# Hybrid attention layer followed by a trunk layer: other steps for the modulation row operations of the attention blocks

## The edit

Units are counted from the start of the program, eight to a block; the step of unit u in its block is (u - 2) % 8 + 2, so `u % 8 == 7` is step 7 and `u % 8 == 2` is step 2. Before, the 80 pairs stood one to a step (with two steps left out) in units 13 to 94. After, no pair stands in a step 7, and each step 2 has two. Ten pairs move from a step 7 through the steps behind it: one pair each of steps 7, 8 and 9 moves one step on. Steps 3 to 6 keep theirs. The fetches follow the new places by the same rule.

```diff
     steps = EARLY_BLOCKS * KC
-    at = [13 + 82 * j // steps for j in range(steps)]
+    free = sorted([u for u in range(13, 95) if u % 8 != 7] + [u for u in range(13, 95) if u % 8 == 2])
+    at = [free[len(free) * j // steps] for j in range(steps)]
     for start, width in ((99, 12), (114, 13)):
```

## The computation

```python
hn = rmsnorm(x, norm_g)
proj = jnp.einsum('bsd,dc->bsc', hn, w_in)          # 256 x 2048 by 2048 x 12292
...
ya = forgetting_attention(qa, ka, to_heads(br[:, :, 0, 2]), f_logit)
yb = chunked_relpos_attention(qb, kb, to_heads(br[:, :, 1, 2]), rel_bias)
yc = stick_breaking_attention(to_heads(br[:, :, 2, 0]), to_heads(br[:, :, 2, 1]), to_heads(br[:, :, 2, 2]))
...
mod = (c_act @ w_mod + b_mod)[:, None, :]           # w_mod is 2048 x 12288
mod_c = (cc_act @ w_mod + b_mod)[None, None, :]
sh1, sc1, gt1, sh2, sc2, gt2 = jnp.split(mod, 6, axis=-1)
```

## The kernel as it stood

| | |
|---|---|
| time, median of 3 runs (2095.1 to 2095.63) | 2095.17 us |
| time of the profiled execution | 2095.09 us |
| its span | 2093.3 us |
| busy: TensorE matmul, weight load | 2057.0 us (98%), 1718.8 us (82%) |
| busy: VectorE, ScalarE, GpSimd | 1650.8 us (79%), 1051.5 us (50%), 124.2 us (6%) |
| in 50 to 325 us of the span: TensorE busy, VectorE busy | 269.98 us and 245.66 us of 275 us |
| granted clock of TensorE, mean over the span | 0.996 |

### One profiled run, no edit

The page is one execution under the profiler, slowest core; times in us unless marked ns, Lnnn a source line. Parts: engine busy times, 40 slices in busy tenths (PEclk is TensorE's granted clock), DMA queues, the critical chain, the costliest instruction groups (busy, mean ns, idle before and its releaser), DMA issues.

```text
span 2093.3 us, 27600 instructions
## 1 busy us (share of the span) xinstructions
PE 2057.0 (98%) x10210; PEld 1718.8 (82%) x10210; DVE 1650.8 (79%) x2456; ACT 1051.5 (50%) x1370; POOL 124.2 (6%) x187
## 2 busy tenths in 40 slices
PE   8999999999999999999999999999999999999998
PEld 7877788888887878787888888788888888878886
DVE  6889989878887887787666786578999999875554
ACT  5655445644444545446335554555555555544443
POOL 0010110100011111101000000000000000100000
PEclk9999999999999999999999999999999999999999
DMA  9898888788998999886444347567778777667664
GB/s 317 281 289 258 274 280 271 236 267 287 343 351 293 333 335 351 307 302 190 137 128 120 110 137 244 182 209 240 231 233 255 236 233 225 196 221 233 194 194 137
DMA packets 287967, 505.51 MB, mean 241 GB/s; under 512 B 22970, under 2 KB 114592, under 8 KB 286064
## 3 DMA queue, kind: packets, MB, share of 16 engines
q1 hardware_dynamic: 276896, 468.77, 68.2%
q0 software_dynamic: 10960, 35.31, 6.0%
HBM read 489.30 MB, written 23.88 MB: 245 GB/s over the span
## 4 chain that ended last, share of the span: by engine, by line
PE 51%; DVE 1%; DMA 1%; ACT 0%; issue 0%; ACTq 0%; DVEq 0%
PE gemm_ps L2206 24%; PE ps L2772 7%; PE gemm_ps L2772 7%; PE ps L2777 4%; PE gemm_ps L2777 4%; PE ps L2628 1%; PE gemm_ps L2800 1%; DMA w_raw<-in_w_out_dram 1%; PE ps L2700 0%; DVE w_lo L1300 0%; PE ps L2651 0%; PE ps L2650 0%; PE gemm_ps L2808 0%; PE ps L2611 0%; PE ps L2594 0%; PE ps L2575 0%
## 5 line engine op out<-in xcount | busy, mean ns | idle before, releaser
L1300 DVE TENSOR_TENSOR w_lo<-w_raw,w_hi 128x1024 fp32r<-128x1024 f32 (+1 forms) x688 | 829.8, 1214 | 310.3 <-ACT w_hi L787 306.4
L787 ACT ACTIVATE w_hi<-w_raw 128x1024 fp32r<-128x1024 f32 (+1 forms) x688 | 716.5, 1053 | 601.5 <-PE gemm_ps L2206 228.9
L2206 PE MATMUL gemm_ps<-w_hi,a_both 128*128 128x512 f32 x2880 | 929.3, 396 | 10.5 <-DVE w_lo L1300 7.4
L2206 PEld LDWEIGHTS gemm_ps<-w_hi,a_both 128*128 128x128 f32 x2880 | 541.4, 188 | 135.4 <-DVE w_lo L1300 10.7
L2206 PE MATMUL gemm_ps<-w_lo,a_both 128*128 128x512 f32 x1440 | 561.8, 390 | 0.0
L2206 PEld LDWEIGHTS gemm_ps<-w_lo,a_both 128*128 128x128 f32 x1440 | 271.1, 188 | 54.0 <-issue 1.0
L2772 PE MATMUL ps<-a_both,w_hi 128*128 128x512 f32 x672 | 169.0, 392 | 0.0
L2772 PE MATMUL gemm_ps<-a_both,w_hi 128*128 128x512 f32 x640 | 160.3, 392 | 0.0
L2104 DVE SCALAR_TENSOR_TENSOR acc<-gp,cw,acc 128x256 f32<-128x256 f32 x344 | 151.6, 481 | 7.7 <-ACT acc L1227 3.7
L2772 PEld LDWEIGHTS ps<-a_both,w_hi 128*128 128x128 f32 x672 | 120.6, 189 | 21.3
L2206 PE MATMUL gemm_ps<-w_hi,ft_hi 128*128 128x512 f32 (+1 forms) x351 | 135.8, 387 | 2.3 <-DVE w_lo L1300 2.3
(11 more groups left out here) (477 smaller groups left out, 1954.4 us busy)
## 6 DMA issues: line engine op xcount, KB each, us to landing
w_raw<-in_w_in_dram SPq DMA_DIRECT2D x336, 512.0 KB, 4.6
w_raw<-in_w_up_dram SPq DMA_DIRECT2D x336, 256.0 KB, 3.4
mraw<-in_w_mod_dram SPq DMA_DIRECT2D x160, 512.0 KB, 5.9
w_raw<-in_w_down_dram SPq DMA_DIRECT2D x84, 512.0 KB, 4.3
w_raw<-in_w_out_dram SPq DMA_DIRECT2D x64, 512.0 KB, 5.3
mraw_ffn<-in_w_mod_dram SPq DMA_DIRECT2D x32, 512.0 KB, 4.8
w_raw<-in_w_up_dram SPq DMA_DIRECT2D x24, 512.0 KB, 5.2
fold_d<-msum POOLq DMA_DIRECT2D x9, 512.0 KB, 6.2
```

The source lines that it names most:

```text
L787: act.activation(w_hi[:, slot, :, 0:n], raw[:, slot, :, 0:n], ACT.Copy).then_inc(hi_done, 1)
L1300: dve.tensor_tensor(w_lo[:, slot, :, 0:n], raw[:, slot, :, 0:n], w_hi[:, slot, :, 0:n].bitcast(F32), ALU.subtract).then_inc(lo_done, 1)
L2206: mm = pe.matmul(out[:, rt, first:first + n], x[:, chunk0 + k, rt * P:(rt + 1) * P], w[:, slot, kk, first:first + n], start=(k == k0 and p ...
```

## Timing with the edit

New time over old: 1.0015, so close to no change.

| | before | after |
|---|---|---|
| median of 20 runs each | 2095.18 us (2093.13 to 2101.13) | 2098.49 us (2096.99 to 2101.27) |
| ratio to before, 95% interval | | 1.0015 [1.0009, 1.0022] |
| span of the profiled execution | 2093.3 us | 2096.1 us |

The change costs 3.3 us. The engines do the same work: of the page of after, the span and the busy times, nearly those of before.

A forecast was written before the change was run, and what follows sets the result against it. The prediction took VectorE and TensorE to run neck and neck where the change acts. Its terms, about 0.8 us from block 4 and some 0.5 us each from blocks 5 and 6, became 1.2 us likeliest: 2096.4 us, between 2093.6 and 2098.8 us.

The forecast's parts named there:

- no gain, slightly slower, within 0.2%: Whole kernel: 0 to 2 us lost; chance 0.81 within 0.2%, 0.08 faster and 0.11 slower by over 0.2%.
- The likeliest time: Whole kernel: 2096.4 us, from a likeliest loss of 1.2 us.
- the sum: Losses from entering block 4 (about 0.8 us) and blocks 5 and 6 (some 0.5 us more each), put at 0 to 2 us.
- at step 4 or 7, at unchanged times: After block boundaries: TensorE's short waits shrink, but it meets VectorE as late as before, so the gain is given back.
- about 0.8 us is passed on to TensorE: From block 4's entry: VectorE about 1.0 us later, less 0.2 us of slack at block 5's copy.
- [F]rom step 3 on, after the doubled step 2, VectorE stands where it stood.: Within a block: splits of steps 8, 9 and 2 come 1.4 us earlier, but VectorE's later times stay unchanged.
- The estimate of 0.5 us each for blocks 5 and 6: Blocks 5 and 6, where ScalarE squares the next heads: some 0.5 us more lost in each.
- The strongest way to slower: At four boundaries the moved pair is exposed, 4 x 1.4 = 5.6 us, giving 2100.8 us; slower by over 0.2% had chance 0.11.

## Looking back

### Why the prediction was right in direction and class, and where its sum was short

A block is eight steps of weight units, and the change gives the first of them, step 2, two pairs of row operations instead of one. The main cause of the measured 3.3 us: at the entry of block 2 this doubled step delays a small copy of VectorE that TensorE needs next, that of the forget-gate sums, by 1.3 us behind VectorE's weight split of step 2. TensorE stands idle for 1.54 instead of 0.21 us, and its granted clock then falls to the lower level (0.50), which costs 1.6 us more: nine matmuls take 3.64 us instead of 2.06 us. With only the three pairs at that entry moved, the kernel took 2097.69 us against 2095.11 us; with the copy put ahead of step 3's split as well, 2095.98 us against 2095.63 us.

- **Forecast: no gain, slightly slower, within 0.2%.** Right: 0.15%, 2098.49 us, near the upper end of the range (2093.6 to 2098.8 us). The likeliest time was 2.1 us too low, and that the range still held it is partly luck: the sum reached 2 us of loss, the range 3.6 us, and the largest term was not in the sum.
- **TensorE's short waits shrink, but it then meets VectorE "at step 4 or 7, at unchanged times".** Right. Its waits for the splits fell from nine to one, and seven waits for the copies of the probabilities, 5.7 us in all, took their place; from block 5 to block 15 the time changes by 0.09 us. With all pairs moved but those at the entries of blocks 2 and 4 the kernel took 2095.52 us against 2095.11 us.
- **Entering block 4, about 0.8 us is passed on to TensorE.** Right in size: the block takes 0.83 us longer in the trace. The path was another, so the size is partly luck: I had VectorE 1.0 us later and 0.2 us of slack at the copy of the probabilities in block 5; it is 0.83 us later, and TensorE meets it earlier, at step 7's split, where it already waited (1.58 instead of 0.76 us) and had no slack. With only that entry changed the trace keeps 0.71 us, and the times differ by 0.2 us, less than their interval.
- **"[F]rom step 3 on, after the doubled step 2, VectorE stands where it stood."** This is the step that failed. The change takes one pair out of the steps ahead and adds one to step 2, so it holds only where VectorE comes to the split of step 2 without a wait. I looked for such a wait at the entry of block 4 alone; at the entry of block 2 VectorE waits 2.73 us for ScalarE, so the moved pair was exposed there in full. The sum had no term for block 2; it measures 2.93 us.
- **A wait was counted only by its length.** The low clock had no place in the sum. Of the 2.93 us of block 2 it is 1.6 us. With the copy late by itself TensorE waited 1.35 us and kept its clock; in that trace 0.90 us was left at block 15, and the kernel took 2095.27 us against 2095.63 us, no measurable loss.
- **The estimate of 0.5 us each for blocks 5 and 6**, from ScalarE's squares, is not borne out: blocks 5 to 15 together take 0.09 us less. With it the terms added up to 1.8 us, though 1.2 us was called likeliest; no reason was given.
- **The strongest way to slower, the moved pair exposed at four boundaries, 2100.8 us.** In the traces two were, those of blocks 2 and 4.

Still open: the low clock was seen in one profiled execution of each kernel, and whether every execution has it is not shown. The granted clock of the whole program, recorded for each execution to 0.001, averages 0.9961 over the 20 executions of the changed kernel and also over the 11 with only the entry of block 2 moved, against 0.9965 and 0.9963 over 33 and 21 of the kernel before; this points the same way but is too coarse to count falls. With all pairs moved and the copy early it is 0.9965, no lower than before, though its profiled execution had the low clock in block 4. Open too is what made the clock fall in block 2 with the doubled step and not with the copy late alone: the wait was 0.19 us longer, and no run separates that from the doubled step itself.

### What to carry to other kernels

Work that is moved from ahead of a wait to behind it is no longer hidden: at every place it goes to, ask what the engine waits for there, and which small operation behind it another engine needs next. A chain that runs without gaps gives back whatever is won between its fixed points. And a longer idle time of TensorE is priced by its length and, where the clock falls behind it, by that too.

### What the runs showed of the hardware that was not expected

How long TensorE stands idle doesn't tell by itself whether it loses its clock. After 1.54 us, in block 2, the clock fell to 0.50 in both kernels that had this wait, and after 2.06 us in block 4 too; after 1.35 us in block 2, and after 1.57 and 1.58 us in block 4, it stayed at 1.00. A low stretch began about 1 us after TensorE had resumed: at 66.88 us it started on the forget-gate sums, at 67.35 us on full products again, and from 68 to 70 us the clock was 0.50. What decides between waits of nearly one length is not shown here.

A low clock that is taken away at one place can turn up at another: with the copy early and all pairs moved, TensorE lost neither time nor clock in block 2, came to block 4 about 2.9 us sooner than with the whole change alone, waited 2.06 us there for VectorE and then ran at 0.50. Block 4 took 27.54 us (25.01 us with the whole change, 24.18 us before), and the kernel 2097.19 us against 2095.11 us.
